# A hybrid RG-LRU and HGRN2 block on eight cores: the negation of the weights' high parts moves from ScalarE to GpSimd

**Profile.** One profiled execution on the slowest core, in us unless ns is written; L12 is line 12 of the kernel. 1 busy time (PEld: TensorE's weight loads), 2 busy tenths in 40 slices (PEclk: granted clock), 3 DMA queues, 4 the chain that ended last, 5 costly groups with the idle time before them and its releaser, 6 DMA issues.

```text
span 416.8 us, 4656 instructions; the slowest of 8 cores (414.7 to 416.8 us)
## 1 busy us (share of the span) xinstructions
PE 405.4 (97%) x1910; PEld 335.0 (80%) x1910; DVE 230.1 (55%) x243; ACT 246.6 (59%) x229; POOL 56.3 (14%) x99
## 2 busy tenths in 40 slices
PE   8999999999999999999999989989999999999994
PEld 7887888888888888888888768878888888888673
DVE  2797986495696239457145141542515639364762
ACT  4694679556995387792467827474576317206611
POOL 0003680020020101002401112012000100000000
PEclk9999999999999999999999999999999999999998
DMA  7974929558259467525798996867935318726201
GB/s 207 322 233 156 191 52 227 133 102 300 58 87 215 148 151 168 127 58 109 208 189 242 220 260 163 226 112 216 246 83 151 66 36 253 252 103 205 98 0 50
DMA packets 11109, 66.94 MB, mean 161 GB/s; under 512 B 1616, under 2 KB 1616, under 8 KB 4944
## 3 DMA queue, kind: packets, MB, share of 16 engines
q0 software_dynamic: 7488, 50.33, 50.4%
q1 hardware_dynamic: 3456, 16.30, 12.4%
q10 hardware_dynamic: 144, 0.00, 0.0%
HBM read 66.11 MB, written 0.52 MB: 160 GB/s over the span
## 4 chain that ended last, share of the span: by engine, by line
PE 88%; DMA 9%; ACT 1%; issue 1%; DVE 0%; DVEq 0%; SPq 0%; ACTq 0%
PE prod L1328 29%; PE prod L1340 21%; PE mix L1389 10%; PE mix L1340 7%; PE prod L1275 6%; DMA hi<-pairs 5%; PE prod L1521 4%; DMA lo<-pairs 3%; PE mix L1328 3%; PE prod L1516 2%; PE prod L1414 2%; PE mix L1427 1%; DMA R<-xT 1%; PE mix L1405 1%; PE mix L1398 1%
## 5 line engine op out<-in xcount | busy, mean ns | idle before, releaser
L1328 PE MATMUL prod<-xh,hi 128*128 128x512 f32 x208 | 81.3, 391 | 0.0
L1328 PE MATMUL prod<-xh,lo 128*128 128x512 f32 x208 | 81.0, 389 | 0.0
L1328 PE MATMUL prod<-xl,hi 128*128 128x512 f32 x208 | 80.9, 389 | 0.0
L562 ACT ACTIVATE lo<-hi 128x2048 fp32r<-128x2048 f32 x22 | 41.8, 1908 | 43.6 <-DMA hi<-pairs 43.6
L1340 PE MATMUL prod<-hi,xh 128*128 128x512 f32 x128 | 50.5, 394 | 0.0
L1340 PE MATMUL prod<-lo,xh 128*128 128x512 f32 x128 | 49.9, 390 | 0.0
L1340 PE MATMUL prod<-hi,xl 128*128 128x512 f32 x128 | 49.8, 389 | 0.0
L1328 PEld LDWEIGHTS prod<-xh,lo 128*128 128x128 f32 x208 | 39.0, 188 | 8.2
L1328 PEld LDWEIGHTS prod<-xh,hi 128*128 128x128 f32 x208 | 39.1, 188 | 8.0
L1328 PEld LDWEIGHTS prod<-xl,hi 128*128 128x128 f32 x208 | 39.1, 188 | 8.0
L419 POOL DMA_DIRECT2D lo<-pairs x22 | 19.0, 881 | 130.5 <-ACT lo L562 130.5
(11 more groups left out here) (236 smaller groups left out, 727.7 us busy)
## 6 DMA issues: line engine op xcount, KB each, us to landing
hi<-pairs POOLq DMA_DIRECT2D x22, 1024.0 KB, 8.1
lo<-pairs POOLq DMA_DIRECT2D x22, 1024.0 KB, 9.7
WO<-w_out SPq DMA_DIRECT2D x4, 2048.0 KB, 10.7
gwh<-gates POOLq DMA_DIRECT2D x4, 512.0 KB, 8.5
gwl<-gates POOLq DMA_DIRECT2D x4, 512.0 KB, 6.1
raw<-pairs SPq DMA_DIRECT2D x3, 512.0 KB, 16.3
XC<-xT SPq DMA_DIRECT2D x3, 512.0 KB, 13.0
I<-xT SPq DMA_DIRECT2D x2, 512.0 KB, 8.6
```

The costliest lines, as they stand in the source:

```text
L562: A(lo[i][:], hi[i][:], ACT.Copy, scale=-1.0).then_inc(minus_high, 1)
L1328: ins = M(product(g)[:, half * HALF:(half + 1) * HALF], w[:, i % 2, k], u[:, half, k], start=(first and k == 0), stop=(last and k == KD - 1))
```

**Old kernel.**

- median of 3 runs: 420.02 us (419.76 to 420.17)
- the profiled execution's own time: 418.54 us
- span of its slowest core: 416.8 us (8 cores: 414.7 to 416.8)
- TensorE busy: 405.4 us, 97%
- VectorE busy: 230.1 us, 55%
- ScalarE busy: 246.6 us, 59%
- GpSimd busy: 56.3 us, 14%
- DMA: 66.94 MB, mean 161 GB/s
- granted TensorE clock: 0.992 to 1.000 by core

**Computes.**

```python
u = rmsnorm(x, pre_norm_w)
lru_x, lru_gate, q, f_raw, v, hgrn_gate = split(u @ w_in)        # 1024 x 6144 weights
xc = causal_depthwise_conv(lru_x, conv_w, conv_b)                # 4 taps
r = sigmoid(xc @ lru_w_a + lru_b_a)                              # 4 blocks of 256 x 256
i = sigmoid(xc @ lru_w_x + lru_b_x)
log_a = -LRU_C * r * softplus(-lru_lambda)
h = scan(exp(log_a), sqrt(-expm1(2 * log_a)) * (i * xc))
y_lru = h * silu(lru_gate)

f = lb + (1 - lb) * sigmoid(f_raw)
o = hgrn2_chunked(silu(q), 1 - f, v, log(f))                     # 8 heads of 128 x 128
y_hgrn = rmsnorm(o, hgrn_gnorm_w) * silu(hgrn_gate)
out = x + rmsnorm(concat([y_lru, y_hgrn]) @ w_out, post_norm_w)
```

**Modification.** GpSimd writes `-hi` into `lo` itself, in two halves per entry (128x1024 of a pair, 128x512 of a gate entry), after it has waited for the high load and before it issues the low load; `minus_part` and all its calls go from ScalarE. The slots of pairs 14 to 23 change, and the final output weights' buffers with them. In the forget stage gate product 2 moves ahead of forget slab 1, the second transposes ahead of the keys of head 3, and the product that makes HGG ahead on VectorE; values 2 and 3 are computed half by half, so that V0 is done with before V1.

```diff
@@ -56,8 +56,8 @@
 
 
 SLOT = [0, 1, 2, 3, 0, 1, 2, 3, 0, 1,
-        0, 1, 2, 3, 0, 1, 2, 0, 1, 3,
-        0, 1, 2, 3]
+        0, 1, 2, 3, 1, 2, 0, 1, 2, 3,
+        1, 2, 0, 3]
 
 
 
@@ -136,7 +136,7 @@
             Et = [sb(f"E{i}", [P, T], c=c) for i in range(2)]
         pwo, o2s = sb("pwo", [P, D]), sb("o2s", [P, T])
         o2h, o2l = sb("o2h", [P, T], F32R), sb("o2l", [P, T], F32R)
-        WOh = {1: sb("WOh1", [P, 4, D], F32R)}
+        WOh = {2: sb("WOh2", [P, 4, D], F32R)}
         G, YH, OT, XO = sb("G", [P, T]), sb("YH", [P, T]), sb("OT", [P, D]), sb("XO", [P, D])
         WOh[3] = sb("WOh3", [P, 4, D], F32R)
 
@@ -181,7 +181,7 @@
             VHa = hb("VHa", [P, 4, GW])
 
         sb("keep_K", [P, T])
-        WOh[2] = sb("WOh2", [P, 4, D], F32R)
+        WOh[1] = sb("WOh1", [P, 4, D], F32R)
         sb("keep_KEt", [P, (before_QO - 4 * T - 16 * D) // 4])
         Hh, Hl = [sb(n, [P, HALF], F32R) for n in ("Hh", "Hl")]
         S, QE = rstd_b, K
@@ -321,7 +321,7 @@
             if name == "q":
                 return quarter_done, j + 1
             if name == "V":
-                return (first_half_done, 1) if j == 2 else (prod_done, JOB["V", 4 * (j // 2) + 3] + 1)
+                return (prod_done, JOB["V", 2 * j + 1] + 1) if j % 2 else (first_half_done, j // 2 + 1)
             return prod_done, JOB[name, 2 * j + 1] + 1
 
         with nc.Block() as blk:
@@ -364,7 +364,7 @@
                 def load_out(i):
                     sp.dma_start(WO[i][:], w_out[i]).then_inc(wout_landed[i], 16)
 
-                for i, nj in ((1, ("q", 10)), (0, ("q", 11)), (3, ("V", 2)), (2, ("V", 3))):
+                for i, nj in ((3, ("q", 10)), (0, ("q", 11)), (2, ("V", 2)), (1, ("V", 3))):
                     sp.wait_ge(*pair_done(PAIR[nj]))
                     load_out(i)
                 sp.wait_ge(diagonal_done, 1)
@@ -381,7 +381,8 @@
             @blk.gpsimd
             def _(pool):
                 n = [0]
-                TT = pool.tensor_tensor
+                TT, TS = pool.tensor_tensor, pool.tensor_scalar
+                negated = [0]
 
                 def step(ins):
                     n[0] += 1
@@ -414,8 +415,12 @@
                 def low_part(e):
 
                     name, j = ENTRIES[e]
-                    pool.wait_ge(minus_high, e - RAW + 1)
-                    to = gwl if name == "G" else lo[SLOT[PAIR[name, j]]]
+                    to, high_to = (gwl, gwh) if name == "G" else (lo[SLOT[PAIR[name, j]]], hi[SLOT[PAIR[name, j]]])
+                    pool.wait_ge(*landed(e, False))
+                    for half in range(2):
+                        negated[0] += 1
+                        TS(to[:, half], high_to[:, half], -1.0, None, ALU.mult).then_inc(minus_high, 1)
+                    pool.wait_ge(minus_high, negated[0])
                     pool.dma_start(to[:], source(e), accum_op=ALU.add).then_inc(landed(e, True)[0], 16)
 
                 def high(name, j):
@@ -425,7 +430,6 @@
                     low_part(ENTRY[name, j])
 
                 pool_tmp = [der[:, TMP + i] for i in range(8)]
-                TS = pool.tensor_scalar
 
                 def series(ks):
 
@@ -493,6 +497,7 @@
 
                 high("q", 5)
                 high("F", 1)
+                low("q", 5)
                 pool.wait_ge(own_scanned, KD)
                 step(pool.memset(keep[:], 1))
                 step(pool.memset(keep[:].rearrange("p (c t) -> p c t", t=P)[:, :, 0:1], 0))
@@ -510,13 +515,12 @@
                 pool.affine_select(out=md, in_=md, compare_op=ALU.is_ge, fill=0, base=0,
                                    pattern=[[SUB, P // SUB], [1, SUB]], channel_multiplier=-1).then_inc(masks_ready, 1)
 
-                low("q", 5)
                 low("F", 1)
                 high("q", 6)
                 high("q", 7)
-                high("F", 2)
                 low("q", 6)
                 low("q", 7)
+                high("F", 2)
                 low("F", 2)
                 high("q", 8)
                 high("q", 9)
@@ -547,19 +551,6 @@
                         nc.scalar.preload_act_table_set(name)
 
                 LOG_EXP, SIGMOID = "natural_log_exp_and_others", "sigmoid_and_others"
-                negated = [RAW]
-
-                def minus_part(name, j):
-
-                    e = ENTRY[name, j]
-                    assert e == negated[0]
-                    negated[0] += 1
-                    act.wait_ge(*landed(e, False))
-                    if name == "G":
-                        A(gwl[:], gwh[:], ACT.Copy, scale=-1.0).then_inc(minus_high, 1)
-                    else:
-                        i = SLOT[PAIR[name, j]]
-                        A(lo[i][:], hi[i][:], ACT.Copy, scale=-1.0).then_inc(minus_high, 1)
 
                 def first_tap(i):
                     act.wait_ge(x_scaled, i + 1)
@@ -694,7 +685,6 @@
                 A(der[:, TMP + 1], der[:, TMP + 1], ACT.Exp).then_inc(param_exps, 1)
                 A(der[:, TMP + 2], der[:, TMP + 2], ACT.Exp, scale=-1.0).then_inc(param_exps, 1)
 
-                minus_part("G", 0)
                 act.wait_ge(square_sums_done, 1)
                 act.wait_ge(pool_step, 4)
                 for half in range(2):
@@ -704,12 +694,9 @@
                     A(rstd_b[:, t], rstd_b[:, t], ACT.Exp, scale=-0.5).then_inc(rstd_ready, 1)
                 first_tap(0)
                 first_tap(1)
-                minus_part("X", 2)
                 conv_high(0)
-                minus_part("q", 0)
                 conv_high(1)
                 first_tap(2)
-                minus_part("q", 1)
 
                 for b in range(NB):
                     last = b == NB - 1
@@ -719,38 +706,23 @@
                     lru_gates(2 * b)
                     if not last:
                         first_tap(2 * b + 3)
-                    if b == NB - 2:
-                        minus_part("q", 3)
-                    if last:
-                        minus_part("F", 0)
                     lru_gates(2 * b + 1)
                     table(LOG_EXP)
                     lru_decay(2 * b)
                     lru_decay(2 * b + 1)
                     if not last:
-                        minus_part("G", b + 1)
                         conv_high(2 * b + 2)
                         conv_high(2 * b + 3)
                     lru_factor(2 * b)
                     lru_factor(2 * b + 1)
-                    if b == 0:
-                        minus_part("X", 3)
-                    elif b == 1:
-                        minus_part("V", 0)
-                        minus_part("V", 1)
-                        minus_part("q", 2)
-                    elif last:
-                        minus_part("q", 4)
                     if b < NB - 2:
                         first_tap(2 * b + 4)
 
                 table(SIGMOID)
                 gate_sigmoid(0)
-                minus_part("q", 5)
-                minus_part("F", 1)
                 for h in range(NH):
                     table(SIGMOID)
-                    if h:
+                    if h and h != 4:
                         keys_by_token(h - 1)
                     forget_gate(h)
                     if h == 3:
@@ -760,24 +732,9 @@
                     if h == 0:
                         act.wait_ge(gate_transposed, 1)
                         A(QO[:], mix[0][:], ACT.Copy).then_inc(queries_ready, 1)
+                    elif h == 4:
+                        keys_by_token(3)
                     hist_decay(h)
-                    if h == 1:
-                        minus_part("q", 6)
-                        minus_part("q", 7)
-                        minus_part("F", 2)
-                    elif h == 2:
-                        minus_part("q", 8)
-                        minus_part("q", 9)
-                    elif h == 3:
-                        minus_part("F", 3)
-                    elif h == 4:
-                        minus_part("V", 3)
-                        minus_part("q", 10)
-                    elif h == 5:
-                        minus_part("V", 2)
-                    elif h == 7:
-                        minus_part("q", 11)
-                assert negated[0] == len(ENTRIES)
 
 
                 def exps(n):
@@ -814,10 +771,10 @@
                 act.wait_ge(y_lru_ready, 1)
                 A(Hh[:], H[:, HALF:], ACT.Copy).then_inc(y_lru_high, 1)
                 act.wait_ge(prod_done, JOB["V", 7] + 1)
+                high_out(3)
+                high_out(2)
+                act.wait_ge(state_done, NH)
                 high_out(1)
-                high_out(3)
-                act.wait_ge(state_done, NH)
-                high_out(2)
 
                 act.wait_ge(o_done, 1)
                 for half in range(2):
@@ -1114,6 +1071,11 @@
                 gate_product(0)
                 for h in range(NH):
                     forget(h)
+                    if h == 4:
+
+                        dve.wait_ge(gate_transposed, 2)
```

(32 more changed lines are left out.)

**Effect.** New time over old: 1.135, so slower.

The changed kernel takes 476.94 us (median of 4, 474.89 to 477.88) against 420.0 us: ratio 1.135, 95% interval 1.1311 to 1.1388. It is 57 us slower.

A forecast was written before the change was run, and what follows sets the result against it. The prediction took TensorE to bound the kernel, busy 405.4 of 416.8 us. Waits of 4.2 us gone and 1.0 us given back summed to -3.2 us, so 416.8 us was forecast, between 415.3 and 419.4 us.

The forecast's parts named there:

- The size of the negation: GpSimd's negation of a pair in two halves, estimated at 2.6 to 3.5 us from a memset of 1.28 us.
- Where the length was priced: At q5, needed by gate product 2 by about 210 us: landing at 209 to 211, TensorE waiting 0 to 1 us.
- The rival that the prediction named: GpSimd collides with VectorE, halves take 3 us or more: q5 wait 4 us, later entries 2 us, about 421.8 us; slower: 0.09.
- The gain of the new order: Forget stage: slots of q6 and q7 freed 10.9 us earlier save 2.7 us, an unblocked ScalarE key copy 1.5 us.
- The 0.5 us for the keys of head 3: Forget stage: these keys wait for a VectorE product behind the forget product of head 4, perhaps 0.5 us lost.

**Why the prediction was wrong.**

The prediction was 416.8 us, between 415.3 and 419.4 us, a gain of 3.2 us: 4.2 us of TensorE's waits gone and 1.0 us given back. Measured were 476.9 us, a loss of 57 us.

**The main cause of the measured outcome** is the length of GpSimd's negation: 3.12 us for 128x1024, 6.2 us for a 1 MB pair of weights that ScalarE negated in 1.9 us, in an engine that also issues all high and low loads of these weights in program order. The old kernel with nothing changed but the negations on GpSimd takes 474.5 us (one run), as the changed one (476.9 us); the changed kernel with nearly all negations cut to 128x8 and the rest left out takes 420.7 us, with every wait of GpSimd's program and the order of its loads left as they are, and that is no more than the kernel before, which took 421.5 us beside these runs (ratio 0.998, 0.996 to 1.000).

**The size of the negation: wrong, and this step failed first.** The prediction took 2.6 to 3.5 us for a pair, from a 1.28 us row of GpSimd setting a tile of 128x1024 to zero. That instruction reads nothing, and it is no measure of one that does: with nothing else running, setting to zero takes 0.95 us and the multiplication by -1 2.78 us, so a pair takes 5.6 us at best. The Trainium skill, "GPSIMD Engine Reference", section "4.1 Engine selection", says that a one-input elementwise operation on GpSimd runs at roughly line rate, and two-input ones about twice as slow as on VectorE. For the two-input subtraction the measurement agrees: 2.34 us, where VectorE's two-input products of this size took 1.22 us. For the one-input multiplication it differs: 2.77 us, longer than the subtraction.

**Where the length was priced: wrong.** The prediction looked for a price at one entry alone, q5 (the pair that the moved gate product 2 now needs earlier), and found 0 to 1 us. TensorE did wait 0.6 us for q5, but by luck: GpSimd took 5.5 us and not 2.6 to 3.5 us for it, and the load behind it 8.4 us and not 10 to 11 us. The other 46 us of waits came at entries that the sum left out: 15.8 us before the forget stage (two sets of gate weights and the pair q3) and 30.4 us after q5. The sum that was missing is GpSimd's own round: wait for the landing (10 to 11.5 us), negate, issue the low load, and only then the next high loads. In the forget stage nine entries took it 127.2 us (six landings, 63.8 us, and nine negations, 54.5 us), where the kernel before went through them in 88.5 us at TensorE's pace. Each round starts where the last one ended, so the delay of one entry is added to the next, and the first pair of the last values (V2) comes 20.9 us late in one wait.

With negations cut to half the width (the other half left out), 3.7 us per pair and so just above the assumed 2.6 to 3.5 us, the nine entries took 109.9 us, and the kernel took 441.0 us (+4.7%), with TensorE waiting 22 us for low parts. No run has a negation inside the assumed range. A straight line from the run with 0.7 us per pair (420.7 us) to this one gives 434 to 440 us for it; that is an estimate, and rather too high, since the time rises more steeply the longer the negation. So this step most likely would have failed with the assumed length too, but by how much was not shown.

**The rival that the prediction named: right condition, wrong price.** It said that negations of 3 us or more per half, or a slowed VectorE, would end at 421.8 us, with 4 us of waiting for q5 and 2 us later. The halves did take 3.1 us, and VectorE's busy time did grow from 230.1 to 248.0 us; the time was 476.9 us. Collision with VectorE is the smaller part: it lengthens the negation from 2.78 us alone to 3.06 us beside VectorE. At the 14 us of kernel time per us of pair that the runs with 3.7 and 6.2 us give, the 0.7 us per pair that the changed kernel has above the lone negation would be near 10 of the 57 us, as an estimate.

**What the idle time itself cost was not in the sum.** After the 20.9 us of waiting the granted clock is 0.50 of 2.4 GHz, and the following 5 us of matmuls run at it; the same follows six shorter waits of 2.6 to 6.7 us. Over the kernel TensorE is busy 14.6 us longer for the same 1910 matmuls, a quarter of the loss. The Trainium skill, "TensorE: Matmul & The Clock Gate", section "What's actually happening", calls the throttled state the default that activity releases; the trace agrees, with 1.00 before the longest wait, 0.50 after it and 1.00 again within 8 us.

**The gain of the new order: right in mechanism, but shown only in part and never as time.** The prediction gave 2.7 us to earlier freed slots and 1.5 us to a ScalarE that no longer waits for landings. In the kernel with 128x8 negations TensorE has neither wait in the forget stage. But a wait of 4.0 us for the second gate weights stands in their place, since their high load goes out 10 us later, behind GpSimd's work on the entries before it; one of these was still negated in full (5.7 us). The two cancel, and what the order would give with every negation short was not measured. With the negations back on ScalarE in the new order the kernel takes 0.5% longer than before: ScalarE waits for landings again and TensorE waits 3.4 us for keys.

**The 0.5 us for the keys of head 3: not seen** with 128x8 negations. That term was a wait for a VectorE product which these keys now stand behind. Where ScalarE negates, it was 1.2 us.

**What to carry to other kernels.**

Price an instruction by a row of the same operation and shape on the same engine. A row of another operation is a guess, and its range should be wide: setting to zero took a third of the time of the multiplication, and even the subtraction, which reads more, took less. When work moves to an engine that also issues the loads, add up that engine's whole round (landing, work, issue) for all entries of a stage and set it against the time in which the busiest engine consumes them; the slack of one entry tells nothing of the others, since delays of an in-order queue add up. An engine that is 14% busy isn't free if its waits stand in program order between loads.

**What the runs showed of the hardware.**

- GpSimd's multiplication by a constant of 128x1024 float32 takes 2.77 us and of 128x512 1.49 us, so 2.5 ns per element of a partition and some 0.2 us of fixed time. The subtraction of two tiles takes less, 2.34 us, than the multiplication of one by a constant.
- The sharing between GpSimd and VectorE goes both ways, and neither stops for the other. Four negations (12.5 us in all) and ten of VectorE's products of two 128x1024 tiles (15.5 us in all), started within 0.1 us of each other, ran side by side. The negations took 3.06 us instead of 2.78 us, the products 1.52 us on average, the last of them with no negation beside them, instead of 1.22 us. In the changed kernel this shows in this group of VectorE, which took 1223 ns before:

```profile
L973 DVE TENSOR_TENSOR I<-I,XC 128x1024 f32<-128x1024 f32 x8 | 12.3, 1538 | 41.3 <-ACT I L574 41.3
```
